# Own rows' norm moved into the context heads; modulation matmuls in four column groups; constants in one transfer; 32 early casts from the heads on

**Trace summary.** The page is one execution under the profiler, slowest core; times in us unless marked ns, Lnnn a source line. Parts: engine busy times, 40 slices in busy tenths (PEclk is TensorE's granted clock), DMA queues, the critical chain, the costliest instruction groups (busy, mean ns, idle before and its releaser), DMA issues.

```text
span 3083.2 us, 42540 instructions; the slowest of 8 cores (3018.0 to 3083.2 us)
## 1 busy us (share of the span) xinstructions
PE 2444.3 (79%) x15096; PEld 1410.4 (46%) x15096; DVE 1119.0 (36%) x1979; ACT 1032.0 (33%) x1807; POOL 507.4 (16%) x617
## 2 busy tenths in 40 slices
PE   3498973977877778859989994987979898896776
PEld 1244431433333333324434442765757666664554
DVE  3533344335665565551111265221223222221221
ACT  2311114246666666551101131422323232232321
POOL 1000000001111110010000001322324324232311
PEclk8697796999998997769999997998989999998888
DMA  9799967998898887668998667999899898999996
GB/s 198 150 169 171 157 117 168 123 113 116 110 133 109 113 119 108 89 89 121 142 154 118 116 203 219 198 192 228 188 222 207 205 217 201 220 169 172 163 173 111
DMA packets 84636, 484.79 MB, mean 157 GB/s; under 512 B 38320, under 2 KB 39216, under 8 KB 57424
## 3 DMA queue, kind: packets, MB, share of 16 engines
q0 software_dynamic: 73200, 428.44, 82.0%
q1 hardware_dynamic: 11232, 53.63, 6.1%
HBM read 890.09 MB, written 167.89 MB: 343 GB/s over the span
## 4 chain that ended last, share of the span: by engine, by line
DMA 40%; PE 38%; ACT 8%; DVE 6%; issue 6%; POOL 1%; DVEq 0%; ACTq 0%; POOLq 0%; SPq 0%
DMA D_out<-big 27%; PE ps L487 17%; PE ps L1254 5%; PE ps L1853 4%; DMA big<-D_w_pab 3%; DMA big<-D_xs,big 3%; PE ps L283 3%; DMA big<-D_w_ada 2%; PE ps L2246 2%; DMA big<-D_x_own 2%; DMA big<-D_x_ctx 1%; DMA big<-D_w_up_e 1%; PE ps L1538 1%; PE ps L1539 1%; ACT big L2277 1%
## 5 line engine op out<-in xcount | busy, mean ns | idle before, releaser
L487 PE MATMUL ps<-big 128*128 128x512 bf16 (+3 forms) x2880 | 646.3, 384 | 33.8 <-DMA big<-D_w_pab 20.0
L2246 PE MATMUL ps<-big 128*128 128x256 bf16 x4992 | 586.2, 282 | 106.9 <-DVE big L2306 65.1
L2246 PEld LDWEIGHTS ps<-big 128*128 128x128 bf16 x4992 | 501.9, 101 | 195.9 <-issue 118.9
L487 PEld LDWEIGHTS ps<-big 128*128 128x128 bf16 (+2 forms) x2880 | 275.0, 101 | 381.1 <-issue 120.8
L2277 ACT ACTIVATE big<-ps,big 128x256 bf16<-128x256 bf16 x624 | 288.8, 600 | 418.2 <-PE ps L2226 418.2
L2306 DVE SCALAR_TENSOR_TENSOR big<-ps,big 128x512 f32<-128x512 f32 x312 | 220.1, 746 | 369.9 <-DMA D_out<-big 269.6
L2260 PE MATMUL ps<-big 128*128 128x512 bf16 x1248 | 290.5, 389 | 8.6 <-ACT big L2277 6.6
L1254 PE MATMUL ps<-big 128*128 128x512 bf16 x1024 | 276.2, 408 | 5.8 <-DVE big L1080 4.9
L2180 POOL DMA_INDIRECT D_out<-big x78 | 124.6, 1597 | 700.9 <-DVE big L2306 557.8
L2299 DVE TENSOR_TENSOR big<-ps,big 128x512 bf16<-128x512 f32 x78 | 53.9, 691 | 508.9 <-PE ps L2246 508.9
L2260 PEld LDWEIGHTS ps<-big 128*128 128x128 bf16 x1248 | 122.2, 100 | 160.6 <-issue 34.5
(11 more groups left out here) (330 smaller groups left out, 2631.7 us busy)
## 6 DMA issues: line engine op xcount, KB each, us to landing
big<-D_w_ada POOLq DMA_DIRECT2D x24, 2048.0 KB, 34.2
big<-D_w_down_e POOLq DMA_DIRECT2D x21, 2048.0 KB, 47.0
big<-D_w_gate_e POOLq DMA_DIRECT2D x20, 2048.0 KB, 52.0
big<-D_w_up_e POOLq DMA_DIRECT2D x20, 2048.0 KB, 40.7
D_bf_up<-D_w_up_e POOLq DMA_DIRECT2D x12, 2048.0 KB, 49.9
D_bf_gate<-D_w_gate_e POOLq DMA_DIRECT2D x12, 2048.0 KB, 67.9
big<-D_bf_up POOLq DMA_DIRECT2D x12, 2048.0 KB, 28.8
big<-D_bf_gate POOLq DMA_DIRECT2D x12, 2048.0 KB, 45.5
```

What stands on the lines that cost most here:

```text
L487: i = pe.matmul(bank(b)[0:m, 0:n], w[:, kc, m0:m0 + m], rhs[:, kc, t0:t0 + n], start=(kc == 0), stop=(kc == nk - 1))
L2246: i = pe.matmul(bank(b)[:, h * CAP:(h + 1) * CAP], w[:, kc, fc * 128:(fc + 1) * 128], xgT[s % 2][:, kc, :], start=(kc == 0), stop=(kc == K ...
```

**Timings so far.**

- median of 3 runs: 3086.89 us (3078.8 to 3237.71)
- the profiled execution: 3084.79 us, span 3083.2 us on the slowest core
- spans of the cores: 3018.0 to 3083.2 us, granted TensorE clock 0.884 to 0.906

**Computes.**

```python
cond = jax.nn.silu(c)
mod = cond @ w_ada[l] + b_ada[l]                       # 2048 -> 12288, six pieces of D = 2048
sh_a, sc_a, gt_a, sh_m, sc_m, gt_m = split(mod, 6)
h = rmsnorm(x, norm_mix_g[l]) * (1.0 + sc_a) + sh_a
x = x + gt_a * hybrid_mixer(h, ...)                    # latent attention and mLSTM, 8 heads each, two projections
h = rmsnorm(x, norm_ffn_g[l]) * (1.0 + sc_m) + sh_m
x = x + gt_m * hier_moe(h, ...)                        # 32 experts, 2048 -> 512 -> 2048, top-k routing
```

**Change tried.**

- The context rows go to a tile `hc` of their own (the room of `oaT` and `hmT`), so that `hT` can take the own rows. The own rows' load, squares, scaling, transposition and shift are cut into eight blocks, one at the end of each context head.
- Each modulation matmul takes its 128x32 stationary tile `cond[:, kc, :]` (column 0 the vector, the rest zeros) to one of four groups of 32 PSUM partitions, by kc modulo 4; a matmul with `four` (ones in rows 0, 32, 64, 96) adds the four partial sums and turns the row into columns. The bias is added there, from a table in the constants. All pieces are taken to columns, and the two gate rows are stored from them.
- Pieces 0 to 7 load into `hT` and one more buffer, pieces 8 to 19 in halves of 1 MB into three buffers, pieces 20 to 23 into `hmT` and `oaT` in the own stage. Twelve pieces are before the own stage instead of fifteen behind piece 7.
- Nine and four loads of constants become one and one; the first three pieces are issued ahead of the memsets. The order of blocks and pieces at the start is another, and ScalarE squares a block ahead.
- `w_if`, `w_ckv` and `w_kpe` are loaded once and kept for the own stage.
- 32 matrices instead of 35 are cast early: none in the own stage, 26 in the heads, 6 in the projections; the expert stage reads 64 as float32.

```diff
-        EARLY = [i for i in range(3 * N_EXP) if i % 2][:35]
+        EARLY = [i for i in range(3 * N_EXP) if i % 2][:32]
+        OWN_CASTS = 0
...
+        hc = Room(big, r1_top, base_top).get(KC * T, BF16, shape=[KC, T])
...
-            sp.dma_start(out=ident_f, in_=consts_d[:, 0:128]).then_inc(*J("consts"))
...
-            sp.dma_start(out=cT, in_=cT_d).then_inc(*J("consts", "all"))
+            sp.dma_start(out=cst, in_=consts_d).then_inc(*J("consts", "all"))
...
+        def half_pool(g, n, h):
+            m = 2 * (n - FIRST) + h
+            if m < 2:
+                g.wait_ge(*W("pe_adl", "mm", 5))
+            elif m >= 3:
+                n3, h3 = divmod(m - 3, 2)
+                g.wait_ge(*W("pe_adl", "mm" if h3 else "half", FIRST + n3))
+            g.dma_start(out=wada_h[m % 3].rearrange("p (a k) n -> p a (k n)", a=2),
+                        in_=w_ada[n][:, h * 4096:(h + 1) * 4096].rearrange("p (a n) -> p a n", a=2)).then_inc(*J("wadh%d" % (m % 3), n, h))
...
         def later_mm_pe(pe, n):
...
-                i = pe.matmul(bank(b, parts=1), cond[:, kc:kc + 1], wada_l[n % 3][:, kc, :], start=(kc == 0), stop=(kc == KC - 1))
+                q = 32 * (kc % 4)
+                i = pe.matmul(bank(b)[q:q + 32, :], cond[:, kc, :], w, start=(kc < 4), stop=(kc >= KC - 4))
...
+                i = pe.matmul(bank(b)[:, j:j + 1], row4[n % 2][:, j * 128:(j + 1) * 128], four)
...
+            v.tensor_tensor(modT[:, 4 * n:4 * n + 4], bank(pe_bank["adl", "col", n])[:, 0:4],
+                            smallp[:, SP_BADA + 4 * n:SP_BADA + 4 * n + 4], ALU.add).then_inc(*I("v_adl", "col", n))
...
-        START = "x0 p0 x1 p1 x2 p2 x3 p3 x4 p4 x5 x6 x7 p5 p6 p7".split()
-        IN_HEAD = [[11, 12], [13, 14], [15, 16], [17], [18], [19], [20], [], [21, 22]]
-        OWN_PIECES = {1: 21, 3: 22, 5: 23}
+        START = "x0 x1 x2 p0 x3 x4 p1 x5 x6 p2 x7 p3 p4 p5 p6 p7".split()
+        IN_HEAD = [[10], [11], [12], [13], [14], [15, 16], [17], [18, 19]]
...
         def ctx_pe(pe):
...
             for hh in range(H):
                 ctx_head_pe(pe, hh)
-                for n in IN_HEAD[hh]:
-                    later_pe(pe, n)
+                norm_tr_pe(pe, "no", nxso, hh)
...
             for hh in range(H):
                 ctx_head_dve(v, hh)
-                for n in IN_HEAD[hh]:
-                    later_dve(v, n)
+                own_rows_dve(v, hh)
+                if hh + 1 < H:
+                    rstd_dve(v, "no", hh + 1)
...
         def own_sp(sp):
-            after(sp, ("pe_mc", "u", 7, 7), ("v_mc", "st", 7, 7), ("a_mc", "sb", 7))
-            norm_sp(sp, "no", x_own)
+            after(sp, ("v_rope", "end"), ("a_rope", "end"), ("v_gc", "gates"))
+            for tb in range(8):
+                if tb >= 2:
+                    sp.wait_ge(*W("a_no", "xs", tb - 2))
+                sp.dma_start(out=nxo[tb % 2], in_=x_own[tb * 128:(tb + 1) * 128, :]).then_inc(*J("nx%d" % (tb % 2), "no", tb))
...
         def own_pe(pe):
-            norm_pe(pe, "no", OWN_PIECES)
             after(pe, ("v_no", "hT", 7, 1))
-            gate_mm_pe(pe, "go", tab_o)
-            kv_pe(pe, "ko", kv_o)
+            gate_mm_pe(pe, "go", hT)
+            later_pe(pe, 20)
+            kv_pe(pe, "ko", kv_o, hT)
+            later_pe(pe, 21)
             gate_tr_pe(pe, "go", tab_o, True)
+            later_pe(pe, 22)
...
-        CASTS = [3, 3, 3, 3, 3, 3, 3, 2]
+        CASTS = [4, 4, 3, 3, 3, 3, 3, 2]
```

More of the change, by code:

```diff
@@ L138, in build @@
         A = Room(big, SBUF_BYTES)
[L139 to L145, removed]
+        cst = A.get(832, F32)
+        ident_f, ones_f, mlmask = (cst[:, i * 128:(i + 1) * 128] for i in range(3))
+        dmask = cst[:, 384:448].rearrange("p (a b) -> p a b", a=8)
+        cv10, rtc, flag = cst[:, 448:458], cst[:, 464:528], cst[:, 528:529]
+        smallp, cT = cst[:, 544:800], cst[:, 800:816]
         invf, sgn = cv10[:, 0:1], cv10[:, 1:2]
-        C_EPS, C_LNK, C_ONE, C_ZERO, C_LNS = (cv10[:, i:i + 1] for i in (2, 3, 4, 5, 7))
-        tri_b = A.get(128, BF16)
-        rtc = A.get(64, F32)
+        C_EPS, C_LNK, C_ONE, C_ZERO, C_LNS, four = (cv10[:, i:i + 1] for i in (2, 3, 4, 5, 7, 8))
         two_e, first8, unit7, pj4 = rtc[:, 0:32], rtc[:, 32:40], rtc[:, 40:47], rtc[:, 48:52]
+        cst_b = A.get(512, BF16)
+        ident_b, ones_b, tri_b, maskA = (cst_b[:, i * 128:(i + 1) * 128] for i in range(4))
+        tabs_top = A.top
         tabs = A.get(NBLK * 4, I32, shape=[NBLK, 4])
         widx = A.get(N_UNIT * 4, I32, shape=[N_UNIT, 4])
[L153 to L156, removed]
         negbig = A.get(1, F32)
@@ L159, in build @@
         sh_a, sh_m = modT[:, 0:16], modT[:, 48:64]
-        cond = A.get(KC, BF16)
+        cond = Room(big, tabs_top + 1280, tabs_top).get(KC * 32, BF16, shape=[KC, 32])
         small = Room(big, A.top + 512, A.top)
@@ L230, in ada_act, with whole, half_at @@
             a.wait_ge(*W("consts", "all"))
-            a.activation(cond, cT, AF.Silu).then_inc(*I("a_ada", "cond"))
-        later_top = SBUF_BYTES - 4096 - 28672
+            a.wait_ge(*W("v_ada", "cond"))
+            a.activation(cond[:, :, 0], cT, AF.Silu).then_inc(*I("a_ada", "cond"))
+        later_top = SBUF_BYTES - 32768
         A.top = later_top
-        wada_l = [x.rearrange("p h t -> p (h t)").rearrange("p (k n) -> p k n", n=512) for x in (oaT, hmT)] + [A.get(KC * 512, BF16, shape=[KC, 512])]
-        rowb_l = [A.get(512, F32, parts=1) for _ in range(3)]
-        badab_l = [A.get(512, F32, parts=1) for _ in range(3)]
+        wada_h = [A.get(8 * 512, BF16, shape=[8, 512]) for _ in range(3)]
         cosC = A.get(T, BF16, parts=64)
         sinC = A.get(T, BF16, parts=64)
+        nsq = Room(big, A.top, A.top - 4096).get(D, BF16)
+        row4 = [A.get(512, F32) for _ in range(2)]
+        assert A.top <= SBUF_BYTES
+        def whole(tile):
+            return flat(tile).rearrange("p (k n) -> p k n", n=512)
+        wada_f = [whole(hT[:, 0:8, :]), whole(hT[:, 8:16, :]),
+                  Room(big, later_top + 16384, later_top).get(KC * 512, BF16, shape=[KC, 512])]
+        wada_e = [whole(hmT), whole(oaT)]
+        FIRST, HALVES = 8, 20
+        def half_at(n, h):
+            return (2 * (n - FIRST) + h) % 3
         def first_pool(g, n):
@@ L258, in later_gate_pool @@
[L258 to L269, removed]
+            g.dma_start(out=wada_f[n % 3].rearrange("p (a k) n -> p a (k n)", a=4), in_=w_ada[n].rearrange("p (a n) -> p a n", a=4)).then_inc(*J("wadf%d" % (n % 3), n))
@@ L271, in later_pe @@
+        GATES = ("gt0", "all"), ("gt1", "all")
         def later_pe(pe, n):
@@ L280, in later_mm_pe @@
             b = take(pe)
-            pe.wait_ge(*W("wadl%d" % (n % 3), n))
             for kc in range(KC):
-                i = pe.matmul(bank(b, parts=1), cond[:, kc:kc + 1], wada_l[n % 3][:, kc, :], start=(kc == 0), stop=(kc == KC - 1))
+                h, k = divmod(kc, 8)
+                if n < FIRST:
+                    w = wada_f[n % 3][:, kc, :]
+                    if kc == 0:
+                        pe.wait_ge(*W("wadf%d" % (n % 3), n))
+                elif n < HALVES:
+                    w = wada_h[half_at(n, h)][:, k, :]
+                    if k == 0:
+                        pe.wait_ge(*W("wadh%d" % half_at(n, h), n, h))
+                else:
+                    w = wada_e[n % 2][:, kc, :]
+                    if kc == 0:
+                        pe.wait_ge(*W("wade%d" % (n % 2), n))
+                q = 32 * (kc % 4)
+                i = pe.matmul(bank(b)[q:q + 32, :], cond[:, kc, :], w, start=(kc < 4), stop=(kc >= KC - 4))
+                if kc == 7:
+                    i.then_inc(*I("pe_adl", "half", n))
             i.then_inc(*I("pe_adl", "mm", n))
@@ L286, in later_mm_pe @@
             pe_bank["adl", n] = b
-        def in_columns(n):
-            return n < 8 or 12 <= n < 20
         def later_col_pe(pe, n):
[L292 to L299, removed]
+            b = take(pe)
+            pe.wait_ge(*W("v_adl", "row", n))
+            for j in range(4):
+                i = pe.matmul(bank(b)[:, j:j + 1], row4[n % 2][:, j * 128:(j + 1) * 128], four)
+            i.then_inc(*I("pe_adl", "col", n))
+            emptied[b] = ("v_adl", "col", n)
+            pe_bank["adl", "col", n] = b
         def later_row_dve(v, n):
             v.wait_ge(*W("pe_adl", "mm", n))
[L303 to L308, removed]
+            if n >= 2:
+                v.wait_ge(*W("pe_adl", "col", n - 2))
+            v.tensor_copy(row4[n % 2], bank(pe_bank["adl", n])).then_inc(*I("v_adl", "row", n))
         def later_col_dve(v, n):
-            if in_columns(n):
-                v.wait_ge(*W("pe_adl", "col", n))
-                v.tensor_copy(modT[:, 4 * n:4 * n + 4], bank(pe_bank["adl", "col", n])[:, 0:4]).then_inc(*I("v_adl", "col", n))
+            v.wait_ge(*W("pe_adl", "col", n))
+            v.tensor_tensor(modT[:, 4 * n:4 * n + 4], bank(pe_bank["adl", "col", n])[:, 0:4],
```

(145 more changed lines are left out.)

263 lines of the change are left out of this document (110 added, 153 removed).

**Effect.** The kernel now needs 1.3% less time.

| | before | after |
|---|---|---|
| median of 4 runs | 3082.85 us (3065.82 to 3237.71) | 3038.8 us (3027.87 to 3053.67) |
| the profiled execution | 3084.79 us, span 3083.2 us | 3053.67 us, span 3052.1 us |
| spans of the cores | 3018.0 to 3083.2 us | 2982.8 to 3052.1 us |

The ratio of the runs after to those before is 0.9873, with a 95% interval of 0.9833 to 0.9914: 26 to 52 us less, 39 us in the middle, where 80 us were forecast. In some runs of most kernels the cores of one half of the chip, or of both, have a lower granted clock and the time is some per cent longer (3237.71 us is such a run); the ratios leave these out. The profiled execution of after is the slowest of its four, so the two profiles differ by 31 us only, and stage times of after are a little long.

A forecast was written before the change was run, and what follows sets the result against it. It took a mostly TensorE-idle stretch before the own stage as removable, and context heads as held equally by transfers and TensorE: -91 + 15 + 12 - 20 + 12 = -72, with a little back -80 us, 3007 us (2960 to 3062, 8 in 10).

The forecast's parts named there:

- -91 us for the stretch in which TensorE is busy 28.5 us, and 15 us back for the pieces in the own stage: Between last context head and first own gate matmul: 91 us vanish; modulation rounds and transpositions moved elsewhere, the former costing 15 us.
- 12 us more in the context heads, which cover the transpositions too: Context heads: 2 MB more of transfers at 172 GB/s add 12 us, with 13.3 us of transpositions hidden under them.
- the fear of 49 us for the bytes of the rows: Context heads, strongest contrary case: wholly transfer-bound, 8 MB of rows cost 49 us; kernel ends at about 3095 us.
- The start should lose about 20 us: Kernel start: DMA share of 0.46 at 130 to 160 us and transfers begun earlier save about 20 us.
- The casts in the heads are counted as nothing: Heads: 26 casts against 28 by then, counted as no change in time.
- The experts lose 12 us by three more float32 matrices: Expert stage: three more matrices read as float32 through nearly full transfers, 3 x 5 us, about 12 us worse.
- A little back from quieter transfers at the heads' start: Start of the heads: quieter transfers give a little back, taking the sum from -72 to -80 us.

**Why the prediction had the direction and half of the size.**

The change takes the own rows' norm out of the time between the last context head and the own stage, where TensorE waited for it. That is the main cause of the gain, and it was forecast. With the norm alone put back behind the context heads the kernel took 1.0018 of its time before, with the change 0.9873: 45 us, all of the gain and a little more. The second cause is the modulation matmuls in four column groups: with one group alone instead of four the ratio was 0.998, 33 us of loss, of which the stages show 19. The two together are 64 to 78 us, more than the 39 us gained; 13 us lost in the experts and 3 to 13 in the heads are seen, and the rest of the difference is not told apart. The forecast was -80 us, measured were -39 us (26 to 52) in the ratio and -44 us in the medians. That is inside the range of 2960 to 3062 us, but a gain of 1.3%, where more than 2% had been given 0.63 and less 0.34. Point by point:

- **"-91 us for the stretch in which TensorE is busy 28.5 us, and 15 us back for the pieces in the own stage."** Right in kind. From the last context head to the first head's projections it was 177.7 us and is 112.9: -65 us against -76 forecast. The last of the eight blocks still ends behind the last head, where TensorE waits 6.7 us for its shift (core 1).
- **"12 us more in the context heads, which cover the transpositions too."** They took 15 us more (196.8 to 212.1), so the sum was near, by luck: its reason was not the right one. It was counted as 2 MB more of transfers. With 6 MB of the own rows' loads left out the context heads were only 9 us shorter; with the norm, work and loads, put behind them they were 35 us shorter (on one core 12 us of TensorE's own work, 20 us of waits for weights and pieces, 6 us of waits for ScalarE). So the fear of 49 us for the bytes of the rows did not come true either. The norm gives back 35 of the 80 us that it saves behind them. Of these 35 us only 15 show against the kernel before, since the other parts of the change shorten the context heads: with the norm behind them they took 177.3 us where they had taken 196.8. The four column groups are 10 of these 20 us (with one group the context heads took 219 us and not 209, on the four cores whose clock allows the comparison); that three pieces less are the others is not shown. The waits for weights and pieces went from under 1 to 37 us in the median of the cores, at a DMA share of 0.95 before and 0.99 after on one of them, and were 22 us with the norm put behind: more than half of them come with something else in the change. The pieces come in halves into three 1 MB buffers where there were three of 2 MB, and each load is issued only when TensorE has freed its buffer; that the smaller buffers are at fault was not tried alone.
- **"The start should lose about 20 us."** This step failed: 159.7 us before, 159.4 after. It took a DMA share of 0.46 at the end of the start for room that an earlier issue would fill. The last rows did land 34 us earlier (95 us for 129, core 1), but the order of work then held weight buffers that were full from 28 to 59 us on, and the last three pieces were issued only when TensorE freed these, at 104 to 108 us. They landed at 118 to 144 us, where before they had landed at 108 to 135 us: later by 8 to 10 us, not earlier. With the rope steps moved off the rows' heels the first gate matmul stayed at 160.0 us, the last piece landing at 149 us. With the pieces spread between the rows it came at 157.4; the rows then landed at 117 us and the last piece at 137, but VectorE's rope steps kept TensorE from it. Each time one of rows, pieces and rope steps gave way to another. An estimate from the windows: 16 MB of pieces, 8 MB of rows and 1 MB of constants and positions at the 183 GB/s of the change's start (core 1) are 137 us, which is when the last piece landed with the pieces spread. In the change the first gate matmul follows the last piece by 14 us, so 151 us is an estimate of what an order good in all three could reach, some 9 us and not 20 below 159.7. No run got there.
- **"The casts in the heads are counted as nothing."** This failed too: the heads took 727.5 us, not 714.7. On all eight cores TensorE waited 6 to 25 us there for a head's weights, before on none. Four casts in a row are issued on the queue of the weights, and on core 1 the slowest load of a head's weights landed 77 us after its issue (before 48 at most). With the fourth casts moved from the first two heads to the last two, the heads took 717.2 us. But two other kernels with the change's own casts, the one with the rope steps moved and the one with the norm put back, had heads of 720 us, so 3 to 10 us are what the order of casts is shown to cost there. And a cast has no free place: moved to the last two heads they cost the projections 32 us (425.9 for 394.0), and with five of them in the own stage again the heads took 797 us, since VectorE waited 77 to 85 us for the first head's gate tables behind a slow store.
- **"The experts lose 12 us by three more float32 matrices."** 1128.2 to 1141.5 us, +13, and a kernel that cast 35 again had 1127 us. The other kernels with 32 casts, the same in this stage, had 1134 to 1165 us, all above the two with 35, so the direction is seen each time and the size only roughly.
- **"A little back from quieter transfers at the heads' start", -8 us.** Nothing of it was seen; it is the same room that the casts left in the own stage, where the DMA share fell from 0.86 to 0.63.

In numbers, then, from -80 to about -40: 20 us of the start that did not come, 13 us in the heads, 11 us in the own stretch, 8 us of hoped-for quiet, 3 us in the context heads. These are 55 us and not 40. They come from the two profiled executions, which are 31 us apart and not 44, since that of after was the slowest of its four; and they are medians over cores whose times differ by 65 to 69 us within one run, while the kernel's time is the slowest core's.

**What to carry to other kernels.**

When idle engine time is filled by moving work earlier, price the place that the work goes to by its slowest loop and not by its bytes: here 80 us were saved behind the context heads and 35 of them were paid inside, of which the bytes explain 9; on one core 12 us were TensorE's own added work and 26 us added waits, for loads and for ScalarE. A load issued earlier gains only when its buffer is freed earlier too; look for what frees the buffer of the last piece before counting a low DMA share as room (here 20 us were counted so, and none came). And a background transfer that shares a queue with weights is not free anywhere: count how many stand ahead of the next needed load.

**What the runs showed of the hardware.**

- Four matmuls of 128x512 on column groups of 32 overlap almost wholly: 16 in 1.05 us against 3.6 us one behind another, the mean of one being 467 and 437 ns. In one group the 128x32 stationary tile took as long as the 128x1 had: 3.6 us for 16 in each kernel's rows.
- A DMA share near 1 is no measure of what is moved. The context heads moved 168 GB/s at 0.99 with the change, 143 GB/s at 0.97 with 6 MB of the own rows' loads left out and 167 GB/s at 0.98 with the norm put back behind them.
- A store of 2048 numbers of 4 bytes landed after 12 us in the change and after 166 us with five casts in flight, and an issue behind it on the same queue stood for 86.7 us, where 0.32 us is usual. The Trainium skill, "DMA: Bandwidth & Descriptors", section "Two DMAs through the same engine are not ordered", says that within one queue of one DMA engine descriptors start in order; the trace agrees, in that the slow store landed at 704.6 us and the first load behind it at 705.4, 145 us after its issue; behind the store of 12 us the same load took 4 us.
- The levels of two sets of comparisons, each on a chip of its own, differ by some tenths of a per cent: the kernel before had a median of 3070.4 us in one and 3083.4 us in the other. Only ratios taken within a set are compared here.
